# Turning products and slot choices on 128 rows, and a second row block of the down weights as fp32 products

## The edit

The activation, `place` and the choice matrices are used on all 128 rows or columns, and the rows behind the 64 slots are cleared by GpSimd once a layer. The down weights' odd blocks, which held one split and one unsplit row block, are now read wholly unsplit: their units are neither copied nor subtracted. The unit numbers in the three engines' orders follow.

```diff
 def split_units(order, j):
-    return 1 if order[j // 4][1] == "d" and j % 2 else 2
+    return 0 if order[j // 4][1] == "d" and j % 2 else 2
...
+        def own_slots(t, e):
+            at = slots_at + t * EPG * SLOTS + e * SLOTS
+            return work[:, at:at + P]
...
-        actT = [cat_cut(2 * D + i * HALF, 3, P) for i in range(2)]
+        actT = [cat_cut(2 * D + i * HALF, 2, P) for i in range(2)]
...
+            def pad_rows(l):
+                pool.wait_ge(logits_done, l + 1)
+                nc.gpsimd.memset(beyond_slots, 0.0).then_inc(padded, 1)
+                pool.wait_ge(padded, 3 * l + 1)
+                nc.gpsimd.memset(act[SLOTS:P, :], 0.0).then_inc(padded, 1)
+                nc.gpsimd.memset(place[SLOTS:P], 0.0).then_inc(padded, 1)
...
-                        copy(actT[e % 2][0], rows[:, 0:3, :]).then_inc(m["actT_hi"], 1)
-                        copy(actT32[:, e % 2, :], rows[:, 3, :]).then_inc(m["actT_hi"], 1)
+                        copy(actT[e % 2][0], rows[:, 0:2, :]).then_inc(m["actT_hi"], 1)
+                        copy(actT32[:, 2 * (e % 2):2 * (e % 2) + 2, :], rows[:, 2:4, :]).then_inc(m["actT_hi"], 1)
...
 def choose_slots(p):
-                            mm(ps[0:SLOTS, BANK_T, e * P:(e + 1) * P], own(t), pick[:, t, :], start=t == 0, stop=t == NT - 1)
+                            mm(ps[:, BANK_T, e * P:(e + 1) * P], own_slots(t, e), pick[:, t, :], start=t == 0, stop=t == NT - 1)
...
-                            last = mm(ps[0:SLOTS, BANK_M, 8 * e:8 * e + EPG + 1], own(t), comb_now[:, t, :],
+                            last = mm(ps[:, BANK_M, 8 * e:8 * e + EPG + 1], own_slots(t, e), comb_now[:, t, :],
...
 def turn_act(e):
-                            last = mm(ps[:, BANK_T, k * P:(k + 1) * P], act.rearrange("p (j k) -> p k j", k=FC)[0:SLOTS, k, :],
-                                      place[0:SLOTS, e, :], start=True, stop=True)
+                            last = mm(ps[:, BANK_T, k * P:(k + 1) * P], act.rearrange("p (j k) -> p k j", k=FC)[:, k, :],
+                                      place[:, e, :], start=True, stop=True)
...
 def down(e, order, between=lambda n: None):
-                            for k in (0, 1, 3, 2):
-                                if k == 3:
+                            for i, k in enumerate((0, 2, 3, 1)):
+                                between(4 * half + i)
+                                if k >= 2:
                                     j = 4 * order.index((e, "d")) + 2 * half + 1
                                     wait_landed(pe, l, p, j)
-                                    w = raw_half(moe_slot(l, j), 1).rearrange("p (n c) -> p n c", n=2)
+                                    w = raw_half(moe_slot(l, j), k - 2).rearrange("p (n c) -> p n c", n=2)
                                     for n in range(2):
-                                        mm(banks[n], actT32[:, e % 2, :], w[:, n, :], start=False, stop=False)
+                                        mm(banks[n], actT32[:, 2 * (e % 2) + k - 2, :], w[:, n, :], start=False, stop=False)
                                     continue
```

More of the change, by code:

```diff
@@ L296, in build @@
         pick_slot, o2 = cut(o2, NT, EPG * SLOTS)
+        beyond_slots, o2 = cut(o2, SLOTS)
+        slots_at = GAIN_AT + D + EPG * SLOTS
         assert o2 <= GAIN_AT + D + 1024
@@ L303, in build @@
         act, o3 = cut(o3, 512)
-        actT32, o3 = cut(o3, 2, P)
+        actT32, o3 = cut(o3, 4, P)
         counts, o3 = cut(o3, 112)
@@ L446, in build @@
         route_step = sem("route_step")
+        padded = sem("padded")
         moe = []
@@ L747, in _ @@
             nc.gpsimd.tensor_tensor(rstd_conv, rvar, minus_half[:, 0:NT], ALU.pow).then_inc(ln_pool, 1)
+            def pad_rows(l):
[4 more added lines that the diff above has]
+                nc.gpsimd.memset(place[SLOTS:P], 0.0).then_inc(padded, 1)
             root(1)
+            pad_rows(0)
             root(2)
             root(3)
+            pad_rows(1)
         @block.scalar
@@ L1107, in one_pass @@
                     copy(pickT[:], ps[:, BANK_P, 0:NT * P].rearrange("p (t s) -> p t s", t=NT)).then_inc(m["misc_out"], 1)
-                    split(p, 18, 21)
+                    split(p, 18, 20)
                     wait_used(act, l, p, 16)
                     lower_rows(p, 1, "g")
-                    split(p, 21, 23)
+                    split(p, 20, 21)
                     tanh(p, 1)
-                    split(p, 23, 26)
+                    split(p, 21, 24)
                     slots_hi(p, 2)
-                    split(p, 26, 36)
@@ L1116, in one_pass @@
-                    wait_used(act, l, p, 30)
+                    split(p, 24, 34)
+                    wait_used(act, l, p, 28)
                     lower_rows(p, 1, "u")
-                    split(p, 36, 40)
+                    split(p, 34, 38)
                     turned(1)
-                    split(p, 40, 43)
-                    wait_used(act, l, p, 38)
+                    split(p, 38, 40)
+                    wait_used(act, l, p, 36)
                     lower_rows(p, 2, "g")
-                    split(p, 43, 45)
+                    split(p, 40, 41)
@@ L1124, in one_pass @@
                     tanh(p, 2)
-                    split(p, 45, 48)
+                    split(p, 41, 44)
                     slots_hi(p, 3)
-                    split(p, 48, 58, LAST if last_pass else MID)
-                    wait_used(act, l, p, 52)
+                    split(p, 44, 54, LAST if last_pass else MID)
+                    wait_used(act, l, p, 48)
                     lower_rows(p, 2, "u")
                     if last_pass:
+                        split(p, 54, 58, LAST)
+                        turned(2)
@@ L1131, in one_pass @@
                         split(p, 58, 62, LAST)
-                        turned(2)
-                        split(p, 62, 66, LAST)
-                        wait_used(act, l, p, 60)
+                        wait_used(act, l, p, 56)
                         lower_rows(p, 3, "g")
-                        split(p, 66, 68, LAST)
+                        split(p, 62, 64, LAST)
                         tanh(p, 3)
-                        split(p, 68, 74, LAST)
-                        wait_used(act, l, p, 68)
+                        split(p, 64, 68, LAST)
@@ L1140, in one_pass @@
+                        wait_used(act, l, p, 64)
                         lower_rows(p, 3, "u")
-                        split(p, 74, 76, LAST)
+                        split(p, 68, 70, LAST)
                         turned(3)
-                        split(p, 76, 80, LAST)
-                        wait_used(act, l, p, 77)
+                        split(p, 70, 72, LAST)
+                        wait_used(act, l, p, 70)
                         y_hi((0,))
                         return
-                    split(p, 58, 62)
+                    split(p, 54, 58)
@@ L1148, in one_pass @@
                     turned(2)
-                    split(p, 62, 65)
-                    wait_used(act, l, p, 60)
+                    split(p, 58, 60)
+                    wait_used(act, l, p, 56)
                     lower_rows(p, 3, "g")
-                    split(p, 65, 67)
+                    split(p, 60, 61)
                     tanh(p, 3)
-                    split(p, 67, 70)
+                    split(p, 61, 64)
                     if first_pass:
@@ L1157, in one_pass @@
                     slots_hi(p + 1, 0)
-                    split(p, 70, 80)
-                    wait_used(act, l, p, 74)
+                    split(p, 64, 74)
+                    wait_used(act, l, p, 68)
                     lower_rows(p, 3, "u")
-                    split(p, 80, 84)
+                    split(p, 74, 78)
                     turned(3)
-                    split(p, 84, 87)
-                    wait_used(act, l, p, 82)
+                    split(p, 78, 80)
+                    wait_used(act, l, p, 76)
                     lower_rows(p, EPG, "g")
                     slots_hi(p + 1, 1)
-                    split(p, 87, 88)
                     slot_weights(p + 1)
@@ L1775, in turned_lo @@
                         dve.wait_ge(m["actT_hi"], p * (2 * EPG) + (2 * e + 2))
-                        low(actT[e % 2][1], ps[:, BANK_T, 0:3 * P].rearrange("p (k s) -> p k s", k=3), actT[e % 2][0]) \
+                        low(actT[e % 2][1], ps[:, BANK_T, 0:2 * P].rearrange("p (k s) -> p k s", k=2), actT[e % 2][0]) \
                             .then_inc(m["actT_out"], 1)
@@ L1815, in one_pass @@
                     turned_lo(0)
-                    split(p, 18, 24)
+                    split(p, 18, 22)
                     gate(p, 1)
+                    split(p, 22, 24)
+                    slots_lo(p, 2)
                     split(p, 24, 26)
-                    slots_lo(p, 2)
+                    if not last_pass:
+                        window_rows(p + 1)
                     split(p, 26, 28)
                     if not last_pass:
```

(77 more changed lines are left out.)

## The computation

```python
def hier_moe(x, norm_w, wg, bg, we, be, w_gate, w_up, w_down):
    ...            # top-1 of 4 groups, then top-2 of the group's 4 experts -> combine[T, 16]
    for e in range(N_EXPERTS):
        a = jax.nn.silu(h @ w_gate[e]) * (h @ w_up[e])          # [T, 512]
        y = y + combine[:, e:e + 1] * (a @ w_down[e])           # [T, 2048]
    return x + y.reshape(B, S, D).astype(x.dtype)
```

## Where the time went without the edit

| what | value |
|---|---|
| median of 3 runs (lowest, highest) | 1507.44 us (1505.35, 1508.17) |
| span of the profiled execution | 1504.4 us |
| TensorE busy | 1451.0 us (96%) |
| VectorE busy | 1322.6 us (88%) |
| ScalarE busy | 1010.7 us (67%) |
| TensorE weight loads busy | 1126.0 us (75%) |
| moved by DMA | 471.55 MB, mean 313 GB/s |
| chain that ended last, by engine | TensorE 59%, VectorE 25%, issue 7%, ScalarE 4% |

### Its profile

The page is one execution under the profiler, slowest core; times in us unless marked ns, Lnnn a source line. Parts: engine busy times, 40 slices in busy tenths (PEclk is TensorE's granted clock), DMA queues, the critical chain, the costliest instruction groups (busy, mean ns, idle before and its releaser), DMA issues.

```text
span 1504.4 us, 20955 instructions
## 1 busy us (share of the span) xinstructions
PE 1451.0 (96%) x6750; PEld 1126.0 (75%) x6750; DVE 1322.6 (88%) x1741; ACT 1010.7 (67%) x1358; POOL 12.1 (1%) x23
## 2 busy tenths in 40 slices
PE   8999999999799999999999999989999999999998
PEld 8998786577677777777777777667777777777775
DVE  4798989964899999999999977689999999999995
ACT  5443444153687878886887866488887787887783
POOL 0000100000000000000000000000000000000000
PEclk9999999999999999999999999989999999999999
DMA  8974543444499999999999993279999999999994
GB/s 219 361 243 147 168 141 104 139 149 171 174 342 410 409 384 386 406 407 368 403 409 371 407 403 150 71 256 391 408 402 362 404 409 387 390 401 375 406 409 196
DMA packets 159756, 471.55 MB, mean 313 GB/s; under 512 B 20922, under 2 KB 40844, under 8 KB 159284
## 3 DMA queue, kind: packets, MB, share of 16 engines
q1 hardware_dynamic: 158148, 466.85, 81.9%
q10 hardware_dynamic: 1520, 3.59, 0.7%
HBM read 468.30 MB, written 4.21 MB: 314 GB/s over the span
## 4 chain that ended last, share of the span: by engine, by line
PE 59%; DVE 25%; issue 7%; ACT 4%; SPq 2%; DMA 2%; DVEq 1%; ACTq 0%; POOL 0%
DVE ring_lo L1225 16%; PE ps L1988 9%; PE ps L1989 8%; PE ps L1990 8%; PE ps L2367 7%; PE ps L2368 7%; PE ps L2401 5%; PE ps L2070 3%; PE ps L2378 2%; ACT split_hi L757 2%; DVE cat L1225 1%; PE ps L2296 1%; DVE x_sb L1748 1%; PE ps L2335 1%; PE ps L1969 1%
## 5 line engine op out<-in xcount | busy, mean ns | idle before, releaser
L1225 DVE TENSOR_TENSOR ring_lo<-ring,split_hi 128x1024 fp32r<-128x1024 f32 x796 | 924.4, 1208 | 69.0 <-ACT split_hi L757 68.6
L757 ACT ACTIVATE split_hi<-ring 128x1024 fp32r<-128x1024 f32 x796 | 779.9, 1051 | 36.0 <-DMA ring<-in_w_in_e 15.2
L2367 PE MATMUL ps<-split_hi,cat 128*128 128x512 f32 x1024 | 411.7, 402 | 10.6 <-DVE ring_lo L1225 9.8
L2368 PE MATMUL ps<-ring_lo,cat 128*128 128x512 f32 x1024 | 402.9, 393 | 0.0
L1988 PE MATMUL ps<-split_hi,cat 128*128 128x512 f32 (+1 forms) x592 | 250.0, 422 | 10.0 <-DVE cat L1225 8.3
L2367 PEld LDWEIGHTS ps<-split_hi,cat 128*128 128x128 f32 x1024 | 193.7, 189 | 74.0 <-DVE ring_lo L1225 27.3
L1989 PE MATMUL ps<-ring_lo,cat 128*128 128x512 f32 (+1 forms) x592 | 230.2, 389 | 0.0
L1990 PE MATMUL ps<-split_hi,cat 128*128 128x512 f32 (+1 forms) x592 | 230.1, 389 | 0.0
L2368 PEld LDWEIGHTS ps<-ring_lo,cat 128*128 128x128 f32 x1024 | 194.1, 190 | 38.2
L757 ACT ACTIVATE cat<-ps 128x512 fp32r<-128x512 f32 (+2 forms) x118 | 72.3, 619 | 148.3 <-PE ps L2378 114.3
L1988 PEld LDWEIGHTS ps<-split_hi,cat 128*128 128x128 f32 x592 | 111.8, 189 | 60.9 <-DVE ring_lo L1225 18.5
(11 more groups left out here) (237 smaller groups left out, 1144.7 us busy)
## 6 DMA issues: line engine op xcount, KB each, us to landing
ring<-in_w_gate SPq DMA_DIRECT2D x128, 1024.0 KB, 7.2
ring<-in_w_up SPq DMA_DIRECT2D x128, 1024.0 KB, 10.2
ring<-in_w_down SPq DMA_DIRECT2D x128, 1024.0 KB, 8.8
ring<-in_w_in_e SPq DMA_DIRECT2D x16, 1024.0 KB, 6.4
ring<-in_w_out_e SPq DMA_DIRECT2D x16, 1024.0 KB, 5.0
ring<-in_w_in_e SPq DMA_DIRECT2D x30, 512.0 KB, 5.0
ring<-in_pool_w_o SPq DMA_DIRECT2D x4, 1024.0 KB, 10.9
ring<-in_w_in_e SPq DMA_DIRECT2D x12, 256.0 KB, 6.2
```

The lines of the kernel that those rows point to most:

```text
L757: return nc.scalar.activation(out, in_, ACT.Copy, scale=scale)
L1225: return tt(dst, full, hi.bitcast(F32), ALU.subtract)
L2367: mm(ps[:, bank, :], tokens, hi[:, k, :], start=q == 0 and k == 0, stop=False)
L2368: last = mm(ps[:, bank, :], tokens, lo[:, k, :], start=False, stop=q == 7 and k == 1)
```

## Measured

Change in run time: +0.94%.

The changed kernel takes 1520.68 us (median of 4 runs, 1516.62 to 1524.08) against 1506.39 us before (4 runs): a ratio of 1.0094, 95% interval 1.0072 to 1.0117. It is 14 us slower, where 11 us faster was forecast. The profiled execution spans 1514.7 us, 10.3 us more than the one of before.

The account below looks back on a forecast made before the run. The prediction took TensorE to hold the two expert stages, plus what little it waits for VectorE. Its terms 22 - 31 + 3 - 5 = -11 us gave 1496 us, range 1478 to 1524 us.

Parts of the forecast that it names:

- a second fp32 block: Down products of the expert stages: one more plain fp32 block per half expert, 64 blocks at 1.72 for 1.38 us, +22 us.
- padded turns: Products turning the activation: on 128 rows, 256 records fall from 0.266 towards a transpose's 0.131 us; 31 of 34 us taken.
- wider slot choices: Slot choices, made twice as wide by the padding, may cost TensorE 3 us more.
- relief of VectorE: Expert stages: VectorE loses 64 subtractions (78 us), ScalarE as many copies; TensorE idles little, so only 5 us gained.
- the way to the other side: Turns: slow from the four-element stride, not rows; padding saves nothing, +20 us, 1527 us; slower by over 0.2%: 0.28.
- The transfers: Whole kernel: transfers are almost continuous, so less than the full sum of -11 us may arrive; no separate size or chance.

## Review

### Why the prediction was wrong

The prediction said 11 us faster, in four terms: a second fp32 block +22 us, padded turns -31 us, wider slot choices +3 us, relief of VectorE -5 us. The kernel became 14 us slower (1520.68 against 1506.39 us, ratio 1.0094, interval 1.0072 to 1.0117). The main cause is the second fp32 block: with it alone, turns and slot choices left on 64 rows, the kernel took 1518.08 us, ratio 1.0093 (1.0064 to 1.0122). The padding, which should have more than paid for it, paid nothing: with the padding alone the kernel took 1510.78 us, ratio 1.0028 (1.0014 to 1.0042), a little slower than before.

- **The second fp32 block, +22 us.** The mechanism held and the unit price too: a block takes 1.72 us of TensorE as plain fp32 where six split products took 1.38. By the distances between the starts of TensorE's products the 64 blocks cost 16 to 18 us (110 us more in fp32 blocks, 92 to 94 us less in split products, some waiting among them); the block alone cost 12 us in time, since 9 us of other waiting went away.
- **The padded turns, -31 us: the step that failed.** It failed twice. First, the size: I took a turn on 128 rows for a transpose on 128 rows (0.131 us for a record, which is one product as the trace lists it), but it fell only from 0.266 to 0.239 us a record: 12 us in all instead of 31. The weights of a turn are read four elements apart, and their load stayed at 325 ns. With the activation laid out contiguous, the load fell to 191 ns on 128 rows and 187 ns on 64, and a record to 0.134 and 0.145 us. So stride, named in the prediction as the way to the other side, was the cause of the slow record, and the rows hardly count. The Trainium skill says as much of the rows (TensorE: Matmul & The Clock Gate, section LDWEIGHTS (loading the stationary operand)): a 32-row load takes as long as a 128-row load, since the columns count; 187 ns on 64 rows against 191 ns on 128 agrees. The prediction's sum for the other side, +20 us, came nearer to the time, though not by its own way: it let the padding save nothing, while the turns did become 12 us shorter.
- **Second, the path.** Even the 12 us that the turns did save did not reach the end. A down product needs the low part of the turned activation (the rest that VectorE subtracts), and VectorE's program has four subtractions (4.6 us) between making the activation and that low part, so the down product starts when VectorE gets there, however early the turn ends. Summed over the starts of the down products, this wait was 14.0 us before and 27.3 us with the padding alone. With the low part moved one subtraction earlier and nothing else it was 2.3 us, and the padded kernel went from 1510.78 to 1490.1 us; the same move on the kernel before took the wait to 1.4 us and the time from about 1506 to 1491.96 us. I had read a TensorE that is 98% busy as the bound; at the start of nearly every down product (27 of 30 waited over 0.15 us) it was VectorE's order, and the recorded ends of TensorE's products hid a part of that wait.
- **The slot choices, +3 us.** Right in kind, a little larger: 5.7 us by the distances between starts.
- **The relief of VectorE, -5 us.** VectorE worked 73.5 us less. With the second block alone some of that came back: 9.0 us less waiting behind gate and up products. In the whole change the padded turns took it up again, since they end earlier and the same four subtractions still stand behind them: the wait at the starts of the down products was 8.4 us with the second block alone and 17.9 us with the padding added (14.0 before). ScalarE's wait for the blocks of the down weights rose from 8.4 to 47.1 us; TensorE's listed waits for split weights did not rise with it (20.6 us before, 19.1 after), so they don't show that it held TensorE; it was not isolated.

What stays open: with the low part earlier, 64-row and padded turns come out alike (1491.96 and 1490.1 us), though the padded ones leave TensorE about 6 us; what holds those two kernels was not isolated. The transfers are a rival that no run tested: in both kernels they move 400 and 406 GB/s in the stretches 540 to 660 and 1160 to 1320 us, against 394 and 396 before. Nor was the whole change tried with the low part earlier, so whether the second block would then cost its full 18 us was not shown.

### What to carry to other kernels

Before pricing a faster step, follow the one that must wait for it: list what the other engines have in their programs between the step's input and the use of its output, and take the longer of the two ways. A busy share of 98% and a short list of waits do not show that the engine sets the time; here one instruction moved ahead of another was worth 13 us. And before a row from another instruction is used as a price, compare its operands' strides, not only its shape.

### What the runs showed of the hardware that was not expected

A turn's weight load of 128 fp32 columns took 325 ns when the columns lay four elements (16 bytes) apart and 191 ns when they were contiguous, on 128 rows; on 64 rows it took 324 and 187 ns. The products behind it did not hide it: a record of load and product cost 0.239 us strided and 0.134 us contiguous on 128 rows. The Trainium skill (SBUF — State Buffer, section Door 1: The DMA port swizzle (why `[64,N]` ≈ `[32,N]`)) speaks of 16-byte lines, with a price for each access that goes to a new line; the measured step from 191 to 325 ns at one element for each 16 bytes agrees with that. The same section of the Trainium skill gives 4 float32 elements as how far one can stride for free; at a stride of 4 the load was not free here (325 against 191 ns), and the measurement decides.

VectorE paid for a strided write too: the product of 64 x 512 with consecutive outputs 128 elements apart took 1147 ns, contiguous 738 ns. Its operands were read in the same order in both.

With the activation contiguous in the changed kernel, TensorE's granted clock fell four times in the expert stages to 0.50 (1.2 GHz) for 3.4 us, each time just after TensorE had waited 2.06 us. In the changed kernel itself it stayed at 1.00 there.

Two products that differ only in 64 or 128 output columns: a load of 128 x 64 took 137 ns and one of 128 x 128 192 ns, and the slot choices of a pass rose from 22.2 / 8 = 2.8 to 27.9 / 8 = 3.5 us.
